# A decoder step with MoE: expert rows scattered to their pairs, and attention scores kept negated

## The edit

The routing table gets a second half: for each expert and slot the place of the pair (token + 520 for the second choice) beside the token. GpSimd scatters each expert's evacuated rows by it into `pairs_dram`; slots without a token hold an index out of bounds and are not written. Gathers of tokens and scatters share GpSimd's order: six gathers first, then a scatter and a gather in turn. After the last scatter, SyncE reads the pairs with five plain DMAs, behind four of six prefetches of the next stage in the first layer. The zero fill of spare rows and the slot index conversion go. In attention the score is computed negated, so that the row minimum is the bias, and the exponential gets a scale of -1.

```diff
-            for r in range(NE * SLOTS, ROWS, P):
-                g.dma_start(slots_dram[r:r + P, :], zeros).then_inc(zeroed, 16)
...
-                for k in range(NE):
+
+                def gather(k):
                     if k >= 2:
                         g.wait_ge(moe_tp, before + k - 1)
                     g.indirect_dma_start(
                         xs[0:SLOTS, k % 2].rearrange("p c f -> p (c f)"), None, h_dram,
...
+                def scatter(k):
+                    g.wait_ge(moe_ya, before + k + 1)
+                    g.wait_ge(moe_yv, before + k + 1)
+                    g.indirect_dma_start(
+                        pairs_dram, bass.IndirectOffsetOnAxis(ap=idx_i[0:SLOTS, NE + k:NE + k + 1], axis=0),
+                        ye[0:SLOTS, k % 2, :], None,
+                        bounds_check=TOPK * T - 1, oob_is_err=False).then_inc((moe_st0, moe_st1)[k % 2], 16)
+
+                for k in range(6):
+                    gather(k)
+                for k in range(NE):
+                    scatter(k)
+                    if k + 6 < NE:
+                        gather(k + 6)
...
-                for t in range(5):
-                    for j in range(TOPK):
-                        g.indirect_dma_start(
-                            yg[0:rows_of(t), t, j, :], None, slots_dram, bass.IndirectOffsetOnAxis(
-                                ap=slot_i[0:rows_of(t), 2 * t + j:2 * t + j + 1], axis=0))\
-                            .then_inc(gathered[t], 16)
...
-                def store_rows(i, k):
-                    sp.wait_ge(moe_ya, i * 2 + (before + k + 1))
-                    sp.wait_ge(moe_yv, i * 2 + (before + k + 1))
-                    sp.dma_start(rows(i * 2 + k), ye[0:SLOTS, k % 2, :]).then_inc(stored[k % 2], 16)
...
                 behind(0, 4)
-                behind(4, 5)
-                store_rows(0, 14)
-                behind(5, 6)
-                store_rows(0, 15)
+                for st in (moe_st0, moe_st1):
+                    sp.wait_ge(st, 16 * (before + NE) // 2)
+                sp.wait_ge(moe_over, layer + 1)
+                for t in range(5):
+                    sp.dma_start(yg[0:rows_of(t), t], pairs_dram.rearrange("(j t) d -> t j d", j=TOPK)[
+                        t * P:t * P + rows_of(t)]).then_inc(gathered[t], 16)
+                behind(4, 6)
...
-                    ins = pe.matmul(ps[:, 7, 0:NE], at_slot[:, j, t, :], of_slot[:, j, t, :],
+                    ins = pe.matmul(ps[:, 7, 0:2 * NE], at_slot[:, j, t, :],
+                                    of_slot[:, j, t].rearrange("p w k -> p (w k)"),
...
-                    ins = e.tensor_tensor(of_slot[:, j], R["mm"][:, j],
-                                          c_["token"].unsqueeze(2).broadcast_to([P, 5, NE]), ALU.mult)
+                    e.tensor_tensor(of_slot[:, j, :, 0], R["mm"][:, j],
+                                    c_["token"].unsqueeze(2).broadcast_to([P, 5, NE]), ALU.mult)
+                    e.tensor_tensor(of_slot[:, j, :, 1], R["mm"][:, j],
+                                    c_["place"][:, 5 * j:5 * j + 5].unsqueeze(2).broadcast_to([P, 5, NE]), ALU.mult)
...
                         ins = s.activation(st[:, k % 3, mp * SEQ:mp * SEQ + w], st[:, k % 3, mp * SEQ:mp * SEQ + w],
-                                           ACT.Exp, bias=nm[:, k % 2, mp:mp + 1],
+                                           ACT.Exp, bias=nm[:, k % 2, mp:mp + 1], scale=-1.0,
...
                         ins = e.tensor_tensor_reduce(st[:, k % 3, mp * SEQ:mp * SEQ + w],
                                                      ps[:, 2 * (k % 2) + mp, 0:w], bias8[:, h % 2, SEQ - w:SEQ],
-                                                     HD ** -0.5, -3e38, ALU.add, ALU.max, mx[:, k % 2, mp:mp + 1])
-                    link(e, ins)
-                    e.tensor_scalar(nm[:, k % 2, :], mx[:, k % 2, :], -1.0, None, ALU.mult).then_inc(att_neg, 1)
+                                                     -HD ** -0.5, 3e38, ALU.add, ALU.min, nm[:, k % 2, mp:mp + 1])
+                    ins.then_inc(att_neg, 1)
```

More of the change, by code:

```diff
@@ L58 @@
 OVF = (PAIRS - TOPK) // SLOTS
-ROWS = (NE + OVF) * SLOTS
 MAXT = (T - 1) // SLOTS
@@ L80 @@
                   ("lt", NE * NE), ("even", 1), ("odd", 1), ("valid", 1), ("iota", NEG),
-                  ("iota99", NEG), ("first", NE), ("eid", NE), ("tile", OVF), ("slot", SLOTS), ("token", 5), ("own", 4)]:
+                  ("iota99", NEG), ("first", NE), ("eid", NE), ("tile", OVF), ("slot", SLOTS), ("token", 5), ("own", 4), ("place", 5 * TOPK)]:
     CONSTS[_name] = (_at, _at + _n)
@@ L124, in geometry @@
     put("token", p + P * np.arange(5)[None] - NOBODY)
+    put("place", p + P * (np.arange(5 * TOPK) % 5)[None] + T * (np.arange(5 * TOPK) // 5)[None] - NOBODY)
     return k
@@ L307, in build @@
         v1 = v0 + 3 * D + PAGES * P
-        mx = take(V, v1, (2, 2))
         nm = take(V, v1 + 4, (2, 2))
@@ L334, in build @@
         slot_f = sb("slot_f", [P, 5, TOPK])
-        slot_i = sb("slot_i", [P, 5 * TOPK], I32)
         pair_w = sb("pair_w", [P, 5, TOPK])
         ovf_i = sb("ovf_i", [1, 1 + OVF], I32)
-        zeros = V[:, 4 * D:5 * D]
         idx_f = sb("idx_f", [P, 2 * TOPK * 5])
-        idx_i = sb("idx_i", [P, NE], I32)
+        idx_i = sb("idx_i", [P, 2 * NE], I32)
+        ov_place = sb("ov_place", [P, 1], I32)
         at_slot = take(V, 8 * D, (TOPK, 5, SLOTS))
-        of_slot = take(V, 8 * D + 10 * SLOTS, (TOPK, 5, NE))
+        of_slot = take(V, 8 * D + 10 * SLOTS, (TOPK, 5, 2 * NE)).rearrange("p j t (w k) -> p j t w k", w=2)
         ov_rel = take(vtmp[:, :, :].rearrange("p a t -> p (a t)"), 4 * SLOTS, (TOPK, 5))
@@ L378, in build @@
         h_dram = nc.dram_tensor("h_dram", [T, D], F32, kind="Internal").ap()
-        slots_dram = nc.dram_tensor("slots_dram", [ROWS, D], F32, kind="Internal").ap()
+        pairs_dram = nc.dram_tensor("pairs_dram", [TOPK * T, D], F32, kind="Internal").ap()
         q_dram = nc.dram_tensor("q_dram", [NB, D], F32, kind="Internal").ap()
@@ L389, in build @@
             "prep", "init tp v lam lame")
-        zero_set, zeroed = sem("zero_set"), sem("zeroed")
         chain = sem("chain")
@@ L531, in experts @@
                 before = NE * layer
-                stored = (moe_st0, moe_st1)
                 def one(w, e):
                     return w[bass.ds(e, 1)].rearrange("o p c f -> (o p) c f")
-                def rows(e):
-                    return slots_dram[bass.ds(e * SLOTS, SLOTS), :]
-                def store_rows(i, k):
-                    sp.wait_ge(moe_ya, i * 2 + (before + k + 1))
-                    sp.wait_ge(moe_yv, i * 2 + (before + k + 1))
-                    sp.dma_start(rows(i * 2 + k), ye[0:SLOTS, k % 2, :]).then_inc(stored[k % 2], 16)
                 load(base, wg[0], (DC, DE))
@@ L562, in experts @@
                         load(b + 2, one(wd, i * 2 + (2 + k)), (2, D), i, 2)
-                        store_rows(i, k)
                 load(base + 44, wg[15], (DC, DE))
@@ L566, in experts @@
                 load(base + 46, wd[14], (2, D))
-                store_rows(0, 12)
                 load(base + 47, wd[15], (2, D))
-                store_rows(0, 13)
                 behind(0, 4)
-                behind(4, 5)
-                store_rows(0, 14)
-                behind(5, 6)
-                store_rows(0, 15)
+                for st in (moe_st0, moe_st1):
[5 more added lines that the diff above has]
+                behind(4, 6)
             experts(MOE0, 0, lambda lo, hi: [kvq_load(KVQ0 + k) for k in range(lo, hi)])
@@ L615, in _ @@
         def _(g):
-            g.memset(zeros[:, :], 0.0).then_inc(zero_set, 1)
-            g.wait_ge(zero_set, 1)
-            g.wait_ge(mm, done(0))
-            for r in range(NE * SLOTS, ROWS, P):
-                g.dma_start(slots_dram[r:r + P, :], zeros).then_inc(zeroed, 16)
             g.wait_ge(mm, done(GOC - 1))
@@ L652, in moe_rows @@
                         bounds_check=T - 1, oob_is_err=False).then_inc((moe_ld0, moe_ld1)[k % 2], 16)
[L653 to L656, removed]
+                def scatter(k):
[11 more added lines that the diff above has]
+                        gather(k + 6)
                 if layer == 1:
+                    g.wait_ge(moe_gu, before + NE)
                     g.dma_start(gfin, a["norm_final"].rearrange("(o n) -> o n", o=1).broadcast_to([P, D]))\
                         .then_inc(ld_bs, 16)
-                for t in range(5):
-                    for j in range(TOPK):
+                o = ovfs[layer]
+                g.wait_ge(moe_idx, layer + 1)
+                n_ovf = g.value_load(ovf_i[0:1, 0:1], min_val=0, max_val=OVF)
+                with g.If(n_ovf > 0):
+                    for t in range(OVF):
+                        g.wait_ge(o["act"], t * 2 + 2)
+                        g.wait_ge(o["dve"], t * 7 + 7)
                         g.indirect_dma_start(
-                            yg[0:rows_of(t), t, j, :], None, slots_dram, bass.IndirectOffsetOnAxis(
```

(43 more changed lines are left out.)

## The program it belongs to

```python
def hierarchical_moe(h, ...):
    ...                                   # gate: (token, expert), two entries per token are not 0
    hid = silu(einsum('td,edf->tef', hf, w_gate)) * einsum('td,edf->tef', hf, w_up)
    y = einsum('tef,efd->td', hid * gate[..., None], w_down)      # D_MODEL 1024, D_EXPERT 256

def diff_attention(q, k_parts, v_parts, q_pos, k_pos, lam, slopes):
    ...
    p = softmax(s + bias, axis=-1)        # 8 heads, 2 maps
    a = p[:, 0] - lam * p[:, 1]
    ...                                   # a @ v
```

## Baseline

| | value |
|---|---|
| median of three runs | 1437.87 us |
| profiled execution, its own time | 1445.11 us |
| span of the trace | 1443.2 us |
| TensorE matmul busy | 1180.5 us (82%) |
| VectorE busy | 768.7 us (53%) |
| ScalarE busy | 593.9 us (41%) |
| GpSimd busy | 185.9 us (13%) |
| DMA | 250.01 MB, mean 173 GB/s |
| `slots_dram<-U` | 32 stores of 512 KB, 5.5 us to landing |

### One profiled run, no edit

How to read it: one execution, slowest core, us unless ns; L and a number is a source line. 1 busy time by engine, 2 the same in 40 slices (tenths; PEclk the granted TensorE clock), 3 DMA queues, 4 the chain that set the end, 5 groups by cost and what they waited for, 6 DMA issues and landing times. The chain is left out here.

```text
span 1443.2 us, 20587 instructions
## 1 busy us (share of the span) xinstructions
PE 1180.5 (82%) x7743; PEld 1020.5 (71%) x7743; DVE 768.7 (53%) x1255; ACT 593.9 (41%) x1147; POOL 185.9 (13%) x127
## 2 busy tenths in 40 slices
PE   1799999997799976799990698894797976799990
PEld 1799999997699976566650698883444876666650
DVE  2322223336922234677763447886976434677765
ACT  4423234443422233455532644431676343455542
POOL 0100000002300000211102004545200001111102
PEclk9899999999899985899995799997698885899995
DMA  8422322222122221599995026656257121599965
GB/s 252 175 94 94 103 89 85 74 77 72 62 89 88 88 87 61 191 382 374 377 341 200 10 96 203 213 210 242 89 191 277 46 78 56 216 379 368 357 241 202
DMA packets 109855, 250.01 MB, mean 173 GB/s; under 512 B 12646, under 2 KB 71294, under 8 KB 101582
## 3 DMA queue, kind: packets, MB, share of 16 engines
q1 hardware_dynamic: 89344, 218.25, 41.8%
q0 software_dynamic: 9296, 24.75, 4.8%
q10 hardware_dynamic: 11142, 6.03, 1.5%
HBM read 225.50 MB, written 31.75 MB: 178 GB/s over the span
## 5 line engine op out<-in xcount | busy, mean ns | idle before, releaser
L1053 PE MATMUL ps<-hT_parts,wh 128*128 128x260 f32 x1280 | 368.0, 288 | 0.0
L1053 PEld LDWEIGHTS ps<-hT_parts,wh 128*128 128x128 f32 x1280 | 248.1, 194 | 0.0
L1446 DVE TENSOR_TENSOR ring_parts<-ring,wh 128x1024 fp32r<-128x1024 f32 x80 | 97.9, 1225 | 248.2 <-ACT wh L733 248.2
L1051 PE MATMUL ps<-x_parts,wh 128*128 128x260 f32 x768 | 219.8, 286 | 7.8 <-ACTq L772 7.0
L1052 PE MATMUL ps<-x_parts,ring_parts 128*128 128x260 f32 x768 | 217.6, 283 | 0.0
L1051 PE MATMUL ps<-V_parts,wh 128*128 128x260 f32 x512 | 148.0, 289 | 7.4 <-DVE U_parts L1562 4.4
L1051 PEld LDWEIGHTS ps<-x_parts,wh 128*128 128x128 f32 x768 | 145.7, 190 | 8.3 <-ACTq L772 7.2
L1052 PE MATMUL ps<-V_parts,ring_parts 128*128 128x260 f32 x512 | 146.7, 286 | 0.0
L1052 PEld LDWEIGHTS ps<-x_parts,ring_parts 128*128 128x128 f32 x768 | 145.5, 190 | 0.0
L1051 PE MATMUL ps<-U_parts,wh 128*128 128x260 f32 x384 | 115.2, 300 | 22.5 <-DVE ring_parts L1449 22.5
L850 ACT ACTIVATE V_parts<-ring 128x2048 fp32r<-128x2048 f32 x64 | 121.0, 1913 | 23.6 <-DMA ring<-in_w_e_up 17.6
(11 more groups left out here) (274 smaller groups left out, 2197.3 us busy)
## 6 DMA issues: line engine op xcount, KB each, us to landing
ring<-in_w_e_gate SPq DMA_DIRECT2D x32, 1024.0 KB, 7.5
ring<-in_w_e_up SPq DMA_DIRECT2D x32, 1024.0 KB, 10.3
ring<-in_w_e_down SPq DMA_DIRECT2D x32, 1024.0 KB, 8.2
ring<-in_w_uv SPq DMA_DIRECT2D x24, 1024.0 KB, 5.5
slots_dram<-U SPq DMA_DIRECT2D x32, 512.0 KB, 5.5
ring<-in_cache_k SPq DMA_DIRECT2D x32, 512.0 KB, 4.4
ring<-in_cache_v SPq DMA_DIRECT2D x32, 512.0 KB, 5.2
ring<-in_w_gmlp_o SPq DMA_DIRECT2D x12, 1024.0 KB, 4.9
```

What stands on the lines that cost most here:

```text
L1051: pe.matmul(to, wh[:, chunk % 2, c, :], x_h, start=first and c == 0, stop=False)
L1053: ins = pe.matmul(to, wh[:, chunk % 2, c, :], rhs_l(c, half), start=False, stop=last and c == DC - 1)
L1446: e.tensor_tensor(low_parts(b, half), w, plain(wh[:, chunk % 2]), ALU.subtract).then_inc(split_lo, 1)
```

## Forecast, written ahead of the run

The prediction took the kernel as bound by different things in each place touched and summed 7 + 10 + 2 + 2 + 1 - 1.5, about 20 us of 1437.9. It forecast 1417 us, range 1407 to 1430.

## On the chip

Run time went down by 1.1%.

The changed kernel takes 1421.36 us (median of four, 1418.8 to 1425.23), the kernel before 1437.06 us in runs beside it: 15.7 us less, a ratio of 0.9889 with a 95% interval of 0.9861 to 0.9918, or 12 to 20 us. The forecast was 1417 us. The profiled spans, 1443.2 and 1420.1 us, lie 23.1 us apart, more than the times, because the profiled execution of before took 1445.11 us, 8 us over its median. So the traces are used here for where the time went, and the ratios for how much.

The account below looks back on a forecast made before the run.

Parts of the forecast that it names:

- two sizes at the end of the first MoE: First MoE's end: scatter lands in some 8 us, reads start near 764; VectorE then paces the combines, end near 780.
- The end of the first MoE: After the last evacuation: scatter and plain reads bring the last combine's end from 790.6 to near 780, 10 us gained.
- Attention: First eight of 32 steps: deleting VectorE's negation frees about 11 us, TensorE becomes the limit, 7 us gained.
- the second half of the step: Early attention steps: with the negation gone, TensorE, at half clock, becomes the limit, leaving 7 us of the 11.
- The end of the second MoE: No prefetch before the store; five reads replace ten GpSimd issues, but all 4.3 MB must still land: 2 us gained.
- The expert loops: Both layers: TensorE is busy 19.7 of 20 us, so lighter DMA and an unblocked SyncE queue give about 2 us.
- The zero fill and the wider table: Zero fill, off the path, gives at most 1 us; wider table and extra VectorE operations cost 1 to 2 us.
- The feared side: GpSimd's order: scatters delay gathers or land slowly, 1 us per expert over 32, about 1450 us; slower 0.05.

## Review

### Why the prediction was right in sum and wrong in one term

**The sum.** The forecast, 1417 us with a range of 1407 to 1430, was 4.4 us under the measured 1421.36. The ratio, 0.9889 (0.9861 to 0.9918), stands for 12 to 20 us of gain where 20 was forecast. The main cause of the measured gain is the end of the first MoE, where the last expert's rows reach DRAM and are read again sooner: 10.9 us. About half of it, 5.4 us, is that the last scatter lands 3.2 us after its issue, where the last store took 8.6 us behind and beside prefetches. All of the MoE change alone made the kernel 13.5 us faster (9 to 18), the attention edit alone 3.3 us (0.4 to 6.3). That the sum came within 4.4 us of the time is in part luck: attention gave less than half of what was forecast for it, and two sizes at the end of the first MoE were off in opposite directions.

**The end of the first MoE: forecast 10 us, measured 10.9.** The mean time from the last evacuation (VectorE's copy of the last expert's result out of PSUM) to the start of the last combine (the last of the weighted sums into `x`) is 33.0 us in two kernels with the old stores and gathers (34.5 and 31.6) and 22.1 us in three kernels with the new scheme (22.2, 22.0 and 22.2). The reading of rows began 15.3 us after the last evacuation in the old trace and 4.8 us in the new one; what followed (the first combine 6.7 and 5.2 us later, then 12.5 and 12.2 us to the start of the last) changed less. Of the last DMA that writes expert rows (a store, or a scatter in the new scheme), the traces show when it was issued and when it landed. All columns are us:

| kernel | last evacuation to its issue | issue to landing | landing to first read | first read to last combine | sum |
|---|---|---|---|---|---|
| before | 5.6 | 8.8 | 0.9 | 19.2 | 34.5 |
| before, attention edit alone | 3.7 | 8.3 | 0.9 | 18.6 | 31.6 |
| before, last two stores moved ahead of the fifth and sixth prefetch | 0.8 | 8.4 | 0.9 | 19.7 | 29.7 |
| the same, and the two prefetches held until all rows were gathered | 0.8 | 6.4 | 0.9 | 18.9 | 26.9 |
| changed, with both prefetches put back ahead of the reads | 1.5 | 6.7 | 0.1 | 17.0 | 25.3 |
| changed | 1.5 | 3.2 | 0.1 | 17.4 | 22.2 |

So the prediction was right that the last store was stuck behind prefetches, but that is the smaller part: 3.1 us of the 10.9 are the earlier issue, and 5.4 us the shorter flight from issue to landing (8.6 us in the mean of the two old kernels, 3.2 in all three new ones); the first read then starts 0.8 us sooner, and reads and combines take 1.6 us less. How long the flight is depends on what else is under way: the same scatter took 6.7 us with both prefetches ahead of it and 3.2 without. The scatter also writes the routed rows alone, where the store wrote all 128; what that is worth wasn't tested. The changed kernel clears the way in one more place: the fourth prefetch landed 4.4 to 6.7 us after the start of the last evacuation in the four kernels with stores in SyncE's queue, and between 0.1 us before it and 3.1 us after it in the four with scatters, where it was issued some 4 us earlier. The stores that stood ahead of it in that queue are gone there, which wasn't tested alone. From the old side, 6.1 us of the 10.9 come from the fifth and sixth prefetch (their place in the queue, 3.3, and their traffic, 2.8); from the new side they are worth 3.1 us. Each variant has one trace, and two traces of the same old code lie 2.9 us apart here, so these shares are rough, and a single share for each part stays open. It wasn't tried to gather indirectly from scattered rows, which would part the scatter from the plain reads.

The prediction's sizes on this path: it gave the scatter some 8 us to land, and it took 3.2; the reads started at 759.55 and not near 764. It gave 16 us from there to the end of the last combine, since tiles would arrive faster than VectorE takes them, and 18.7 were measured: the first tile took 5.2 us to land, the next ones came every 2.55 us, which is VectorE's own pace (two operations of 1.28 us), and the fourth kept VectorE waiting 0.69 us. The two errors partly cancel, and the end came at 778.2 instead of near 780.

The Trainium skill, "DMA: Bandwidth & Descriptors", section "Issuing engines are not separate DMA queues", says that transfers started from different engines end up on the same 16 DMA engines and interleave. The traces agree: the last scatter, issued by GpSimd, took 3.2 us to land with four of SyncE's prefetches ahead of it and 6.7 us with six.

**Attention: forecast 7 us, measured 3.3 us (0.4 to 6.3). This is the step that failed.** In the first eight of 32 attention steps GpSimd multiplies cache pages for the sample tokens (a product of 128x1024 takes 2.35 us). The prediction took VectorE's small negation, which waited for this product, as the cause of the wait, counted its 11 us in the early steps as freed, and expected TensorE to take over and leave 7 us of gain. The runs showed that the wait belongs to the pair of engines and not to the negation. In the changed kernel the next operation that can't run beside the product inherits it: 1.98 us for one column, ending with the product to within 0.02 us. The six long waits summed to 10.9 us before (2.66 + 1.53 + 1.30 + 2.06 + 1.81 + 1.53) and to 10.4 us after. The attention stretch fell from 121.0 to 117.2 us, and to 117.4 us with the attention edit alone. Of this, 2.2 us lie in the first eight steps, about 0.3 us for each, which VectorE paces (it is busy 20.64 of 21 us there in the changed kernel) and which have one operation less (the time from the first score reduction to the ninth step's is 36.7 us in four kernels without the edit and 34.6 us in three with it). The later 24 steps gained nothing, as the prediction said. The rest, some 1.5 us, lies in the last step and behind it and is not clearly the edit's: from the last step's first reduction to the end of the stretch are 10.7 to 12.2 us in the four kernels without the edit and 10.5 to 11.6 us in the three with it. That GpSimd's product holds VectorE was shown by narrowing the last eight products from 1024 to 16 columns: the operation fell to 0.22 us, the stretch to 106.1 us, and the kernel became 12 us faster than the changed one. In that kernel, too, the chain of waits in the early steps ran through VectorE and not through TensorE, so the second half of the step was wrong as well: the stretch was 14.9 us shorter there than before the change, and TensorE did not hold the gain at 7 us.

The Trainium skill, "SBUF — State Buffer", section "Who interferes with whom", says that a VectorE instruction with two inputs in SBUF, or one in a two-port mode such as `tensor_scalar` can enter, shares a port pair with GpSimd, which one of them holds for a whole instruction. The traces agree: the negation (a `tensor_scalar`) waited up to 2.66 us, the one-column operation with two SBUF tensors up to 2.57 us, and the reciprocal, with one input, took 0.16 us beside a running product. By that rule the wait would have been forecast to move to the next operation with two SBUF inputs, as it did.

**The end of the second MoE: forecast 2 us, measured 2.7.** Last evacuation to last combine took 25.1, 25.1, 25.9 and 25.9 us in four kernels with the old scheme and 22.7, 22.9, 23.2 and 22.6 us in four with the new one. No prefetch stands in front of the last store there, and the gain is small, as forecast.

**The expert loops: forecast 2 us, and no more was seen.** The first loop took 179.7, 180.4, 178.9 and 179.8 us with the old scheme and 179.4, 177.9, 178.8 and 180.9 us with the new; the second 182.0, 179.3, 177.0 and 180.9 us against 178.2, 177.9, 179.4 and 176.8 us. The means differ by 0.5 and 1.7 us, while the same code differs by up to 5 us between executions. TensorE was busy 49.91 of 50 us in the changed kernel's second loop, and 12.4 MB less of DMA traffic in all bought nothing that shows above that spread. The whole MoE change gained 13.5 us alone, and its two ends account for 10.9 + 2.7 = 13.6 us of it. The 3.8 us by which the second loop differs between the two profiles is mostly that spread; it is also why the traces (23.1 us apart) promise more than the times (15.7 us).

**The zero fill and the wider table: forecast +1 and -1.5 us.** Both are too small to be seen: the first index table is converted at 575.22 us before and 575.41 us in the changed kernel, and between 575.2 and 577.8 us in all eight. They weren't isolated.

**The feared side.** A loss of 1 us per expert through GpSimd's order of scatters and gathers did not come. GpSimd waits for the evacuation before each scatter (3.2 to 9.6 us in the first layer, mostly 4.4), but it gathers six experts ahead, and the expert loops got no longer.

### What to carry to other kernels

When an engine waits for another engine's long instruction, deleting the instruction that shows the wait does not delete the wait: look for the next one of its kind in the same step, and count little more than the deleted instruction's undisturbed time unless none follows (here it took 0.17 us undisturbed, and a step that VectorE paced got 0.3 us shorter; the others gained nothing). Before a stage ends, look at what stands in the DMA queue ahead of the last store, and at what else is on the DMA engines while it flies: here 11 us of a 1437 us kernel lay between the last evacuation and the last combine, and the flight of the last rows was the largest part. Fewer bytes in a loop that TensorE fills were worth nothing that showed.

### What was not expected of the hardware

A scatter of GpSimd (an indirect DMA) took 0.97 to 1.02 us to issue in 22 of 32 cases in the changed kernel, and 3.03 to 3.15 us in the other ten. In these ten VectorE had just started its subtraction with two SBUF inputs (2.29 us), 0.10 to 0.14 us ahead in nine of them and 0.04 us in one, and the issue ended 0.9 us after the subtraction. Overlap alone is not enough: in eleven of the short cases the subtraction had started only 0.02 to 0.04 us ahead, and it was the subtraction that got a little longer (2.34 to 2.36 us). Timeline of the changed kernel, three scatters:

```profile
641.24 1.00 POOL L639 DMA_INDIRECT pairs_dram<-U,idx_i  x1 [4.39 <-DVE U L1694]
641.85 2.29 DVE L1667 TENSOR_TENSOR hT_parts<-ring,V_parts 128x2048 fp32r<-128x2048 f32 x1 [1.48 <-ACT V_parts L849]
```

```profile
695.51 2.35 DVE L1667 TENSOR_TENSOR U_parts<-ring,V_parts 128x2048 fp32r<-128x2048 f32 x1 [0.83 <-ACT V_parts L849]
695.53 1.01 POOL L639 DMA_INDIRECT pairs_dram<-U,idx_i  x1 [7.94 <-DVE U L1694]
```

```profile
663.29 2.29 DVE L1667 TENSOR_TENSOR hT_parts<-ring,V_parts 128x2048 fp32r<-128x2048 f32 x1 [0.73 <-ACT V_parts L849]
663.42 3.05 POOL L639 DMA_INDIRECT pairs_dram<-U,idx_i  x1 [4.40 <-DVE U L1694]
```

In the third case the subtraction runs until 665.58 and the issue until 666.47. It cost nothing that shows here, where TensorE was busy 49.91 of 50 us in the loop; an indirect DMA on the path would carry the 2 us.
